# The order of weights, blocks and constants on two DMA-issuing engines, and decays without a mask matmul

### Which function is being tuned?

```python
hproj = rmsnorm(x, ln_in_w) @ w_in
qkv, z_g, b_g, a_g, cq, ckv, kr, z_m = jnp.split(hproj, points, axis=-1)
qkv, new_conv = causal_short_conv(qkv, conv_buf, w_conv)
...
g = jnp.cumsum(blocks(g), axis=-1)
decay = jnp.exp(jnp.where(incl, g[..., :, None] - g[..., None, :], -jnp.inf))
k_beta = k * beta[..., None]
lmat = jnp.where(strict, jnp.einsum('bhnid,bhnjd->bhnij', k_beta, k) * decay, 0.0)
tmat = lax.linalg.triangular_solve(lmat + eye, ..., left_side=True, lower=True)
...
attn = jnp.einsum('bhnid,bhnjd->bhnij', q, k) * decay
def step(s, xs):
    v_new = u_c - jnp.einsum('bhid,bhdv->bhiv', w_c, s)
    o_c = (jnp.einsum('bhid,bhdv->bhiv', q_c * jnp.exp(g_c)[..., None], s)
           + jnp.einsum('bhij,bhjv->bhiv', a_c, v_new))
    s = s * jnp.exp(g_last)[..., None, None] + jnp.einsum('bhid,bhiv->bhdv', k_dec, v_new)
    return s, o_c
```

### What does the change do?

Five edits: in the projection, the first two quarters of tile 3 (`FRONT`) are split ahead of the square root and the chain for the norm, the other two right behind it, and not after two further tiles were moved; at the start of `delta_rule` SyncE loads the convolution state and reloads weights ahead of the pair weights, and ScalarE's queue issues the six constants; SyncE sends all eight blocks; part 1 of the weight reloads of a slot stands between the sends of the blocks and the wait for them; and the matmul that adds the mask `neg` to the decays is left out for chunks 0 to 5.

```diff
@@ project, scalar
+            for q in range(2):
+                high(FRONT, q)
             DVE.wait(act, 0, "var1")
             ACTS.done(act.activation(rstd_b[:], act_out[:, 1], ACT.Sqrt), 0, "root")
+            for q in range(2, QUARTERS):
+                high(FRONT, q)
...
-                if FRONT - 1 <= t and t + 1 < N:
+                if FRONT <= t and t + 1 < N:
                     for q in range(QUARTERS):
                         high(t + 1, q)
@@ project, vector: the same with low, the first two behind var1, the others behind rstd
@@ reload_places
-                    place[step // KT, step // HK % 2] = (c, hook in ("start", "y"))
+                    place[step // KT, step // HK % 2] = (c, 0 if hook in ("start", "y") else 1 if hook == "X" and c >= 0 else 2)
@@ delta_rule, sync
             load(0, "k")
-            for dst, src in ((upper, "upper"), (lower, "lower"), (neg, "neg"), (level, "level"), (onehot, "onehot"), (member, "member")):
-                sp.dma_start(dst[:], a[src]).then_inc(consts_in, 16)
+            sp.dma_start(cstate[:], a["cstate"][:, 0:HEADS]).then_inc(cstate_in, 16)
+            fill_weights(-2, 0)
             pair_in_place(0)
             load(1, "k")
...
                 load(1, "v")
-                sp.dma_start(cstate[:], a["cstate"][:, 0:HEADS]).then_inc(cstate_in, 16)
...
-                for b in range(NB // 2):
+                for b in range(NB):
                     rows = slice(BASE * b, BASE * b + BASE)
                     sp.dma_start(blocks_d[c % 2, b], lmat[rows, c % 2, :, rows]).then_inc(blocks_out, 16)
+                fill_weights(c - 2, 1)
                 sp.wait_ge(blocks_out, 16 * NB * (c + 1))
...
-                fill_weights(c, True)
+                if c >= 0:
+                    fill_weights(c, 0)
                 if live(c + 2):
                     bounce(c + 2)
+                else:
+                    fill_weights(c, 1)
                 if c == -2:
                     load_rest()
-                fill_weights(c, False)
+                fill_weights(c, 2)
@@ delta_rule, scalar
+            for dst, src in ((lower, "lower"), (upper, "upper"), (neg, "neg"), (onehot, "onehot"), (member, "member"), (level, "level")):
+                act.dma_start(dst[:], a[src]).then_inc(consts_in, 16)
...
-                if live(c + 2):
-                    send_blocks(c + 2)
@@ delta_rule, tensor
-                        pe.matmul(b[:], upper_r[:], gm_lo[:, half(g)]..., start=False, stop=False)
-                        PE.done(pe.matmul(bank(at("D", f, g)), ident_r[:], neg_r[:, None, :].to_broadcast([P, HF, P]), start=False, stop=True), f, f"D{g}")
+                        last = pe.matmul(b[:], upper_r[:], gm_lo[:, half(g)]..., start=False, stop=not has_q(f))
+                        if has_q(f):
+                            last = pe.matmul(bank(at("D", f, g)), ident_r[:], neg_r[:, None, :].to_broadcast([P, HF, P]), start=False, stop=True)
+                        PE.done(last, f, f"D{g}")
```

More of the change, by code:

```diff
@@ L418, in _ @@
                 DVE.done(dve.tensor_scalar(act_out[:, 1, cut(c)], side[c][:], 1.0 / D_MODEL, EPS, ALU.mult, ALU.add), 0, f"var{c}")
+            for q in range(2):
+                low(FRONT, q)
             ACTS.wait(dve, KT - 1, "sq")
@@ L712, in _, with fill_weights @@
         def _(sp):
+            def fill_weights(c, part):
+                for n in range(len(FILL) - RAW // 2):
+                    for u in range(2):
+                        if RELOADED[n, u] == (c, part):
+                            PE.wait(sp, n, f"w{u}")
+                            load_weights(sp, early, a, N_WHOLE + RAW // 2 + n, u)
             def load(c, *names):
@@ L915, in expand @@
                 ACTS.done(last, c, "Yx")
[L917 to L923, removed]
             act.wait_ge(ones_set, 2)
@@ L1346, in slot @@
                         pe.matmul(b[:], upper_r[:], gm_hi[:, half(g)].rearrange("p h n -> p (h n)"), start=True, stop=False)
-                        pe.matmul(b[:], upper_r[:], gm_lo[:, half(g)].rearrange("p h n -> p (h n)"), start=False, stop=False)
-                        PE.done(pe.matmul(bank(at("D", f, g)), ident_r[:], neg_r[:, None, :].to_broadcast([P, HF, P]), start=False, stop=True), f, f"D{g}")
+                        last = pe.matmul(b[:], upper_r[:], gm_lo[:, half(g)].rearrange("p h n -> p (h n)"), start=False, stop=not has_q(f))
+                        if has_q(f):
+                            last = pe.matmul(bank(at("D", f, g)), ident_r[:], neg_r[:, None, :].to_broadcast([P, HF, P]), start=False, stop=True)
+                        PE.done(last, f, f"D{g}")
                 if far:
```

### Where does the old version spend its time?

How to read it: one execution, slowest core, us unless ns; L and a number is a source line. 1 busy time by engine, 2 the same in 40 slices (tenths; PEclk the granted TensorE clock), 3 DMA queues, 4 the chain that set the end, 5 groups by cost and what they waited for, 6 DMA issues and landing times. The chain is left out here.

```text
span 1175.2 us, 15540 instructions; the slowest of 8 cores (1149.2 to 1175.2 us)
## 1 busy us (share of the span) xinstructions
PE 1043.2 (89%) x6284; PEld 912.7 (78%) x6284; DVE 491.2 (42%) x967; ACT 323.7 (28%) x769; POOL 183.1 (16%) x109
## 2 busy tenths in 40 slices
PE   6987999999999999975869789989997679999996
PEld 4656888888888888774869789888986558876995
DVE  6874454353343343121625533463565752222012
ACT  5631213211111111020314433553442352221000
POOL 4630000000000000031404314431403600000000
PEclk9988999999999999988889898999998789999887
DMA  7344122122122113186372733563240630000861
GB/s 226 121 115 144 54 72 83 61 72 90 55 72 90 56 47 114 57 260 166 125 194 61 180 79 122 130 181 78 65 151 19 154 154 1 1 1 1 323 215 38
DMA packets 66934, 124.19 MB, mean 106 GB/s; under 512 B 16528, under 2 KB 42192, under 8 KB 64560
## 3 DMA queue, kind: packets, MB, share of 16 engines
q1 hardware_dynamic: 59280, 112.13, 33.0%
q10 hardware_dynamic: 7584, 11.08, 2.5%
HBM read 108.81 MB, written 13.29 MB: 104 GB/s over the span
## 5 line engine op out<-in xcount | busy, mean ns | idle before, releaser
L471 PE MATMUL proj_acc<-proj_hn_hi,proj_w_hi 128*128 128x512 f32 (+1 forms) x640 | 251.7, 393 | 18.4 <-DVE proj_w_lo L371 12.9
L471 PE MATMUL proj_acc<-proj_hn_lo,proj_w_hi 128*128 128x512 f32 (+1 forms) x640 | 250.8, 392 | 0.0
L471 PE MATMUL proj_acc<-proj_hn_hi,proj_w_lo 128*128 128x512 f32 (+1 forms) x640 | 250.5, 391 | 0.0
L371 DVE TENSOR_TENSOR proj_w_lo<-early_w_raw,proj_w_hi 128x512 fp32r<-128x512 f32 (+1 forms) x84 | 71.3, 855 | 222.8 <-ACT proj_w_hi L315 222.8
L471 PEld LDWEIGHTS proj_acc<-proj_hn_hi,proj_w_hi 128*128 128x128 f32 (+1 forms) x640 | 119.5, 187 | 47.4 <-issue 15.1
L1258 PE MATMUL gdn_fill<-early_hn_own,early_w_raw 128*128 128x133 f32 (+1 forms) x896 | 113.2, 288 | 40.9 <-DMA early_w_raw<-in_w_tiles 39.4
L1258 PEld LDWEIGHTS gdn_fill<-early_hn_own,early_w_raw 128*128 128x128 f32 x896 | 110.2, 199 | 42.4 <-issue 42.4
L471 PEld LDWEIGHTS proj_acc<-proj_hn_hi,proj_w_lo 128*128 128x128 f32 (+1 forms) x640 | 119.6, 187 | 27.0 <-issue 0.7
L471 PEld LDWEIGHTS proj_acc<-proj_hn_lo,proj_w_hi 128*128 128x128 f32 (+1 forms) x640 | 119.6, 187 | 26.7 <-issue 0.6
L315 ACT CAST proj_w_hi<-early_w_raw 128x512 fp32r<-128x512 f32 (+1 forms) x84 | 50.8, 612 | 232.0 <-PE proj_acc L471 189.2
L1921 PE MATMUL mixo_acc<-all_mix,mixo_ring 128*128 128x133 f32 x448 | 63.5, 310 | 0.0
(11 more groups left out here) (305 smaller groups left out, 1588.8 us busy)
## 6 DMA issues: line engine op xcount, KB each, us to landing
early_w_raw<-in_w_tiles SPq DMA_DIRECT2D x96, 512.0 KB, 8.2
mixo_ring<-in_w_out_tiles SPq DMA_DIRECT2D x14, 1024.0 KB, 5.7
proj_region<-in_xT SPq DMA_DIRECT2D x16, 512.0 KB, 3.8
gdn_Lrep<-scratch_blocks SPq DMA_DIRECT2D x16, 512.0 KB
scratch_k<-all_mix ACTq DMA_DIRECT2D x8, 512.0 KB, 2.6
scratch_v<-all_mix ACTq DMA_DIRECT2D x8, 512.0 KB, 2.6
gdn_kv<-scratch_k SPq DMA_DIRECT2D x8, 512.0 KB, 12.0
gdn_kv<-scratch_v SPq DMA_DIRECT2D x8, 512.0 KB, 14.2
```

Source lines behind the costliest of these rows:

```text
L371: DVE.done(dve.tensor_tensor(w_lo[:, i % SPLIT, :, 0:n], raw_quarter(f, q)[:, :, 0:n], w_hi[:, i % SPLIT, :, 0:n].bitcast(F32), ALU.subtract),
L471: last = pe.matmul(acc_of(t, c)[0:n, :], w[:, i, k % QK, 0:n], h[:, k, cut(c)], start=(k == 0 and j == 0), stop=(k == KT - 1 and j == 2))
```

### How fast was the old version?

| | |
|---|---|
| time, median of 3 | 1173.17 us |
| the profiled execution | 1177.01 us, span 1175.2 us (slowest core, 5) |
| spans of the 8 cores | 1149.2 to 1175.2 us |
| mean granted TensorE clock, core 5 | 0.936 of full speed |
| TensorE busy | 1043.2 us, 89% |
| VectorE busy | 491.2 us, 42% |
| ScalarE busy | 323.7 us, 28% |
| GpSimd busy | 183.1 us, 16% |
| DMA traffic | 124.19 MB, mean 106 GB/s |

### What did the forecast say?

TensorE was taken to bound the kernel almost everywhere, with its idle time to win: 39.4 + 17.9 + 6.6 + 2.8 + 5 - 8 = 63.7 us off 1173.2 gives 1109.5, predicted as 1110 us, range 1098 to 1130.

### Faster or slower?

Faster: a run takes 3.9% less time than it did.

The kernel takes 1124.23 us (median of 4 runs, 1122.34 to 1135.83), beside 1173.39 us before on the same chip: a ratio of 0.961, 95% interval 0.953 to 0.969. That is 49.2 us less, of 63.7 forecast. On another chip the same kernel had a ratio of 0.962 (0.956 to 0.968). Ratios leave out executions in which one die took over 1% longer than the other at a lower granted clock, or which took over 1.5% longer than the fastest of their kernel.

The account below looks back on a forecast made before the run.

Parts of the forecast that it names:

- sends on one engine and three halves ahead of the wait: Slots: three of six weight halves go out before the blocks' return, no longer waiting for ScalarE's sends; 39.4 us mostly goes.
- the 8 us before the fourth fill tile: Stage behind the projection: first weights go ahead of constants and pair weights; counted within the 39.4 us of weight waits.
- The new waiting: Slot -1: its weights, wanted some 26 us earlier, come only about 6 to 10 us earlier; 8 us comes back.
- 39.4 us of waits for fill weights: Stage behind the projection: the fill matmuls' waits for weights should mostly go; the sum takes off all 39.4 us.
- The term for the clock: TensorE runs at its lower clock after each long wait; six or seven fewer such waits give perhaps 5 us.
- the masks' 2.8: Decays: a mask matmul costs one pitch of 0.23 us; twelve fewer give 2.8 us.
- the wait of 6.6 us for the fourth tile's low parts: Projection: this 6.6 us should go, since the tile's first two quarters no longer stand behind the norm's chain.
- 17.9 us before the decays: Chunk 1's decays wait for VectorE, held by the late convolution state; issuing the state second should remove 17.9 us.
- The other side: Slots: replicated blocks queue behind weights; without slack in VectorE's substitution eight slots pay 80 us, some 1189 us; slower 0.03.

### Why was the prediction right, and where it was too high?

The forecast was 1110 us with a range of 1098 to 1130; the time was 1124.2, so 49.2 us came off where 63.7 were summed. The causes were the ones it named. Several of its terms had the wrong size or the wrong place, and part of the agreement is luck.

**Main cause.** TensorE bounds the kernel, and it stood idle behind two program-order chains of SyncE's queue. (1) In the slots, SyncE waited for four small block sends that ScalarE issued only behind its evacuations, and the weights stood behind that wait. With the old order in the slots put back, the stage from slot 0 to slot 6 went from 213.4 back to 232.1 us, and the kernel from a ratio of 0.961 to 0.980. (2) At the start, 12 KB of convolution state stood at the end of the list. With that one load put back, a wait of 21.5 us returned on TensorE, and the stage from the first fill to slot 0 grew by 9.9 us; the kernel's ratio (0.963) can't be told from 0.961. Both chains were read rightly from the waits before.

**Which edit does it in the slots.** The forecast named two, sends on one engine and three halves ahead of the wait. Either alone is enough: with ScalarE's sends back and the early halves kept the stage took 214.5 us, with the halves back and SyncE's sends kept 213.4 on the two cores with full clock. In both, and in the changed kernel, TensorE waited for no weights in this stage on any core; only with both back it did, 13.1 to 18.1 us, and the stage took 232.1. The edits can't be priced one by one and added.

**Weights first at the start.** The forecast took the 8 us before the fourth fill tile in full. With the start's order put back, that wait returned (8.38 us) but the stage grew by 3.9 us only, since the wait for the pair weights fell from 9.1 to 4.0. The queue carries the same bytes in either order. The constants on ScalarE's queue are no help against that: `level` landed 8.8 us behind its issue, against 3.8 before, though only small constants and one store stood ahead of it in ScalarE's queue. The Trainium skill says the same ("DMA: Bandwidth & Descriptors", section "Issuing engines are not separate DMA queues"): DMAs of all issuing engines share the same 16 DMA engines, and another issuer saves its issuing time alone; the trace agrees, with the numbers just given. ScalarE waits for the constants before its first copy, so on core 0 the next fill waited 5.8 us for it, and 0 to 3.0 us on the others; with the start's order put back no core had this wait.

**The new waiting, the term that was mis-sized.** The forecast allowed 8 us for the weights of slot -1 (the slot ahead of slot 0), wanted 26 us earlier than before and issued only 6 to 10 us earlier. That step failed: these six halves went out 17.8 us earlier, and TensorE waited 0.26 us for them. What it met instead on core 5 was the third query pair's weights, 9.1 us (5.1 to 13.6 on the others). The sum also let all of the 39.4 us of waits for fill weights go, and 5.2 stayed, nearly all of it on the next ten halves, which still stand behind the wait for the blocks. And it had no term for ScalarE, whose freeing of the banks of the keys TensorE now waits for, 7.3 us against 2.0. Together 19.6 us where 8 were allowed, so 11.6 too little.

**The term for the clock, on the other side.** Fewer long waits were to give 5 us of faster matmuls. On core 5 the three stages that the change touches lost 56.0 us. Its waits account for 47.1 with the masks' 2.8, so some 9 us are left that TensorE ran faster. That is a remainder and was not isolated; about 3 of them are in the projection, where the wait of 6.6 us for the fourth tile's low parts is gone, the first fill starts 9.8 us earlier, and the granted clock from 70 to 100 us went from 0.79 to 0.89. The masks' pitch of 0.23 us each is seen in the trace, 2.8 us for twelve, and was not timed alone.

**One core for eight.** The sum took its waits from core 5, and that core had the longest: 39.4 us for fill weights against 33.0 in the mean of the eight, and 17.9 us before the decays against 14.4. Core 5 was the slowest not by these waits but by the last stage, which the change does not touch, at 322.0 us against 311.8 in the mean. The mean core lost 52.5 us in the three touched stages. That core 5 ended at 1101.8 us, below the forecast, is luck: 17.4 us of its 73.4 came off in that last stage, where its granted clock happened to be higher.

**The slowest core.** The time is that of the slowest core, and the sum had no term for its clock. In the profiled executions of the changed kernel the slowest was a core whose granted clock fell to 0.81 in the fill stage. There slot 0 to slot 6 takes 222 to 223 us instead of 213.4. Before, die 0 had such stretches as well, and lost less: 235.6 us against 233.9 on die 1, with 14.2 us of waiting for weights against 17.1. That a slow TensorE used up idle time then, which is no longer there, is argued from these numbers and not shown, as no experiment could set the clock. A lower clock in the fill stage does not settle the order of the cores: core 7 had it and ended at 1111.0 us, core 0 had not and ended at 1111.7. Nor did the slowest core fall further behind the mean in general. On the chip of the result it was 10.0 us behind in the one execution known from before and 10.2 to 16.6 after; on the other chip 13.5 to 23.4 before (seven executions) and 11.0 to 14.8 after (four, without one of 1218.8 us).

**The other side.** The forecast's way to a slower kernel, replicated blocks queued behind weights with VectorE's substitution without slack, did not come. It put up to 3 MB ahead of them, about 10 us; the three halves of a slot are 1.5 MB, and SyncE issued them in 1.52 us. VectorE waited 5.5 us for the replicated blocks in all on core 5, where it had waited 16.7, and 6.8 us against 9.7 in the mean of the cores: in slot 1 they were asked for 6.7 us behind SyncE's first block, against 18.5 before.

### What carries over to other kernels?

Where one engine issues nearly all loads in program order, look at each of its waits and ask who must act before it is over: four 8 KB sends in a busy engine's program held back 3 MB of weights in each slot. Put small loads that a busy engine needs soon ahead of large ones, but expect less from changing the order among large ones: here, of 8.4 us won at one load, 5.2 were lost again at the load that was put back. And where the time is that of the slowest of several cores, read the waits on all of them before they are summed: the core read here had the longest, and was the slowest for another reason.

### What did the runs show of the hardware?

The granted clock had a level of 0.81 in long stretches of dense matmuls, between the full 2.4 GHz and the 1.2 GHz level: the changed kernel's core 6 ran at 0.81 from 580 to 640 us, where a group of 16 matmuls took 2.31 us against 1.95 on core 5. It is about 13/16, a step that the Trainium skill names as a current limit ("TensorE: Matmul & The Clock Gate", Part 1, "Peak-current limiter"). By that page the whole die goes to it once a third core runs dense matmuls. This case differs in two points: cores 6 and 7 had it while cores 4 and 5 of the same die were at 0.97 and 1.00, and in the projection all eight cores ran matmuls for 380 us (100 to 480 us, TensorE busy without a gap) at a granted clock of 1.00. The second execution profiled, on another chip, had it on cores 0 to 3. On the chip of four of the experiments, three kernels with the same work in this stage and one part of the change undone each had a granted clock of 0.97 to 1.00 on all cores from 620 to 700 us. What sets it off, and whether it goes with the chip, stays open.
